# Gathers of four experts for 32 tokens, accumulated slab by slab in four column groups

## The chip, the cores and the metric

The kernel runs on one core of one Trainium2 chip. The time is the device time of one execution in microseconds. Work is spread over five engines, each with its own instruction stream: TensorE (PE; PEld is its weight load), VectorE (DVE), ScalarE (ACT), GpSimd (POOL) and SyncE (SP, which only issues DMAs here). They wait for each other on semaphores. The core's 16 DMA engines carry what SP and POOL issue.

## What is computed

One step of a decoder layer for 1024 prompt tokens and 64 sample tokens (1088 in all, 1024 channels, float32): two recurrent branches (S5 and RG-LRU), their merge, a mixer of looked-up experts, a gated embedding and norms. The change touches the mixer alone:

```
q = (tb @ w_q).reshape(PEER_BLOCK, PEER_HEADS, 2, KEY_HALF)
s = jnp.einsum('thsk,hsnk->thsn', q, sub_keys)
sv, si = lax.top_k(s, PEER_TOPK)                       # 16 best of 128 keys, for each half
cand = sv[:, :, 0, :, None] + sv[:, :, 1, None, :]     # 256 pairs
top_s, pos = lax.top_k(cand, PEER_TOPK)
idx = ...                                              # expert = key0 * 128 + key1
g = jax.nn.softmax(top_s, axis=-1)
act = jax.nn.gelu(jnp.einsum('thkd,td->thk', u_tab[idx], tb))
return jnp.einsum('thk,thkd->td', g * act, v_tab[idx])
```

Each token has 8 heads of 16 experts. An expert is one row of U (1024 numbers, for the dot product with the token) and one of V (1024 numbers, to be weighted and added), and the two lie side by side in memory as one row of 8 KB. So 1088 x 128 rows are fetched, 1.14 GB.

## The kernel before

Up to about 1410 us the kernel does the two branches, the merge, the queries and the best keys of each half. Then the expert stage begins, which the change is about. Its tokens lie in nine tiles `t` of 128 (the last has 64), and a tile in slabs of `TOK` = 64 tokens (`J` = 2, `SLABS` = 2, 17 slabs in all).

One gather (L478, on POOL) fetches 128 rows into a slot of `ring`, which has 10: two experts for each of a slab's 64 tokens, one pair of experts on the two halves of the partitions. A tile goes through its 8 heads and 8 rounds `q` of a head, and in a round through its two slabs, so a round is two gathers. `first_gather` and `round_of` number gathers and rounds.

For each gather VectorE takes the dot products of the slot's U half with `xrep` (L1513). `xrep` holds the normed tokens of a slab twice, once for each half of the partitions; SP loads it from memory in two DMAs of 64 rows to a slab (`replicas`, L393), for the next tile's slabs, into one of `REPS` = 4 buffers. For each round ScalarE takes the gelu of both gathers' dots at once (`activations`, L993), and VectorE, one round later, multiplies by the softmax weight (`coef`, L1454) and spreads the result on a diagonal (`dg`, L1459, 64 columns to a gather). TensorE then weighs the V half of both slots (`quad`, L760): for each half of 512 columns and each slab one matmul with the diagonal as weights, into rows 0 to 63 or 64 to 127 of the accumulator `acc`, which is both banks of `psC`. Each float32 matmul stands as two instructions in the trace. Only when a round is weighed are its slots free (`slot_free`), and POOL may issue the gathers that come ten later.

The accumulator of a tile starts with the residual row block x2 (L794, through the unit matrix `ident`) and is emptied by ScalarE at the end (`out`, L1000) before the next tile may start. Then come the tail steps of the finished tile, each set at a fixed round (h, q) of the next tile: squares, mean, root (the norm), `normed`, `turn` (eight transposes), `gain`, `ple` and four parts of `gate3` on TensorE (L775, L781), the sigmoid `gate`, `gated`, and the final norm and its store.

The choice of experts for two heads is a batch (four to a tile). `choose` does it on VectorE in 23 steps, of which one is put behind each gather's dot (two in the last tile), two batches ahead (`LOOK`); `softmax_exp` and `spread` on ScalarE follow at set rounds. `spread` (L985) copies indices and weights into the order of the gathers, 4 copies to a batch in a whole tile. Ahead of the first dot VectorE does the first two batches whole.

The order on every engine is written out by hand. SP's queue is, for each tile: the embedding rows pT, the store of the tile before, x2c of the next tile, and the replicas of its slabs.

Of the kernel before, what the change touches and what calls it, by code (L numbers as in the profile page):

```python
# [8 lines left out]
U32 = mybir.dt.uint32  # L9
# [19 lines left out]
J = 2  # L29
# [3 lines left out]
REPS = 4  # L33
LOOK = 2
# [26 lines left out]
def first_gather(t, h=0, q=0):  # L61

    return P * t + Q * slabs(t) * h + slabs(t) * q


def round_of(t, h, q):

    return HEADS * Q * t + Q * h + q
# [24 lines left out]
def build(nc, a):  # L93
# [45 lines left out]
    dot = put("dot", [P, 2, Q, SLABS])  # L139
    act = put("act", [P, 2, Q, SLABS])  # L140
    coef = put("coef", [P, 2, Q, SLABS])
# [9 lines left out]
    selq = put("selq", [P, 3, 2, 2, Q, SLABS])  # L151
    idxq = put("idxq", [P, 3, 2, Q, SLABS], U32)
# [81 lines left out]
    dg = put("dg", [P, 2, SLABS, TOK])  # L234
    put = region(R2 + 4096 + 18688 + 64, END)
    x3 = put("x3", [P, D])
# [46 lines left out]
    def _(sp):  # L283
# [103 lines left out]
        def replicas(t, gr):  # L387
            i = SLABS * t + gr
            if i >= REPS:
                u = i - REPS  # L390
                sp.wait_ge(g.dot_ok, first_gather(u // SLABS, HEADS - 1, Q - 1) + u % SLABS + 1)
            for j in range(J):
                sp.dma_start(xrep[TOK * j:TOK * (j + 1), i % REPS, :],  # L393
                             a["xn2_scr"][P * t + TOK * gr:P * t + TOK * (gr + 1), :]).then_inc(xrep_in[i % REPS], 16)
# [4 lines left out]
        for gr in range(slabs(0)):  # L399
            replicas(0, gr)  # L400
        sp.dma_start(x2c[:], a["x2_scr"][0:P, :]).then_inc(g.x2c_in, 16)
        for t in range(NT):
            n = rows_of(t)
            if t >= 1:
                sp.wait_ge(g.ple_mm, t)
            sp.dma_start(pT[:, :, 0:n], a["p_T"][:, :, P * t:P * t + n]).then_inc(g.pT_in, 16)
            if t >= 1:
                store(t - 1, P)
            if t + 1 < NT:
                m = rows_of(t + 1)  # L410
                sp.wait_ge(g.x2c_used, t + 1)
                sp.dma_start(x2c[0:m, :], a["x2_scr"][P * (t + 1):P * (t + 1) + m, :]).then_inc(g.x2c_in, 16)
                for gr in range(slabs(t + 1)):
                    replicas(t + 1, gr)
# [7 lines left out]
    def _(pool):  # L422
# [45 lines left out]
        for t in range(NT):  # L468
            for h in range(HEADS):
                batch = 4 * t + h // 2  # L470
                if h % 2 == 0:
                    pool.wait_ge(g.idx_ok, batch + 1)
                for q in range(Q):
                    for gr in range(slabs(t)):
                        n = first_gather(t, h, q) + gr
                        if n >= RING:
                            pool.wait_ge(g.slot_free, n - RING + 1)
                        pool.indirect_dma_start(  # L478
                            out=ring[:, n % RING, :], out_offset=None, in_=a["uv"],
                            in_offset=bass.IndirectOffsetOnAxis(ap=idxq[:, batch % 3, h % 2, q, gr:gr + 1], axis=0),  # L480
                        ).then_inc(gathered[n % RING], 16)
# [3 lines left out]
    def _(pe):  # L485
# [267 lines left out]
        def quad(t, h, q):  # L753
            n0 = first_gather(t, h, q)
            pe.wait_ge(g.diag_ok, round_of(t, h, q) + 1)
            b = q % 2
            last = h == HEADS - 1 and q == Q - 1
            for half in range(2):
                for gr in range(slabs(t)):
                    ins = nc.tensor.matmul(acc[TOK * gr:TOK * (gr + 1), 512 * half:512 * (half + 1)], dg[:, b, gr, :],  # L760
                                           ring[:, (n0 + gr) % RING, D + 512 * half:D + 512 * (half + 1)],
                                           start=False, stop=last, skip_group_check=True)
            ins.then_inc(g.slot_free, slabs(t))
# [24 lines left out]
        for t in range(NT):  # L788
            rows = rows_of(t)
            if t >= 1:  # L790
                pe.wait_ge(g.x3_ok, t)
            pe.wait_ge(g.x2c_in, 16 * t + 16)
            for half in range(2):
                ins = nc.tensor.matmul(acc[0:rows, 512 * half:512 * (half + 1)], ident[0:rows, 0:rows],  # L794
                                       x2c[0:rows, 512 * half:512 * (half + 1)], start=True, stop=False,
                                       skip_group_check=True)
            ins.then_inc(g.x2c_used, 1)
            for h in range(HEADS):
                for q in range(Q):
                    quad(t, h, q)  # L800
                    if t >= 1:
                        if (h, q) == (0, 2):
                            turn(t - 1, P)
                        if (h, q) == (1, 0):
                            ple(t - 1, P)
                        if h == 1 and q < 4:
                            gate3(t - 1, P, q)
# [7 lines left out]
    def _(sc):  # L815
# [163 lines left out]
        def spread(n):  # L979
            sc.wait_ge(g.sel_ok, n + 1)  # L980
            if n >= 3:
                sc.wait_ge(g.diag_ok, 2 * Q * (n - 2))
            for gr in range(slabs(n // 4)):
                for j in range(J):
                    ins = nc.scalar.activation(  # L985
                        selq[TOK * j:TOK * (j + 1), n % 3, :, :, :, gr],
                        sel[TOK * gr:TOK * (gr + 1)].rearrange("p i s (q j) -> p i s q j", j=J)[:, :, :, :, j], ACT.Copy)
            own(ins)
            nc.scalar.activation(idxq[:, n % 3], selq[:, n % 3, 0], ACT.Copy).then_inc(g.idx_ok, 1)

        def activations(t, h, q):
            sc.wait_ge(g.dot_ok, first_gather(t, h, q) + slabs(t))
            nc.scalar.activation(act[:, h % 2, q, 0:slabs(t)], dot[:, h % 2, q, 0:slabs(t)],  # L993
                                 ACT.Gelu_apprx_tanh).then_inc(g.act_ok, 1)

        def out(t, rows):
            sc.wait_ge(g.slot_free, first_gather(t + 1) if t < NT - 1 else T)
            if t >= 1:
                sc.wait_ge(g.y_ok, t)
            nc.scalar.activation(x3[0:rows, :], acc[0:rows, :], ACT.Copy).then_inc(g.x3_ok, 1)  # L1000

        def squares(t, rows, ready):
            if ready is None:
                sc.wait_ge(g.x3_ok, t + 1)
# [3 lines left out]
            nc.scalar.activation(xn3[0:rows, :], x3[0:rows, :], ACT.Square, accum_out=tail_s[0:rows, 0:1])  # L1008
            nc.scalar.activation(tail_s[0:rows, 3:4], x3[0:rows, 0:1], ACT.Copy).then_inc(
# [11 lines left out]
        softmax_exp(0)  # L1021
        spread(0)
        softmax_exp(1)
        spread(1)
        for t in range(NT):
            if t >= 1:
                out(t - 1, P)
            for h in range(HEADS):
# [29 lines left out]
    def _(ve):  # L1058
# [434 lines left out]
        for _ in choose(0):  # L1493
            pass
# [135 lines left out]
```

## Time and profile before

| | us |
|---|---|
| median of 3 runs (4331.61 to 4335.22) | 4334.62 |
| the profiled execution | 4337.17 |
| its span, first to last instruction | 4335.4 |
| DVE busy in the span | 2444.3 (56%) |
| PE busy | 3088.4 (71%) |
| POOL busy | 1432.2 (33%) |
| ACT busy | 622.1 (14%) |
| DMA software queue (the gathers) | 64.4% of 16 engines |
| DMA hardware queue (SP's loads and stores) | 6.0% of 16 engines |

Busy time is the time in which at least one instruction of an engine runs, over the whole span. The expert stage fills the last two thirds of it, and the shares there differ from those of the whole. The profiled execution is one execution, and the rows below are all from it.

### The profile page before, as it was taken

Reading aid. Unit: us, or ns where it says so; the run is one execution under the profiler, and the core shown is the slowest. Engines: PE = TensorE matmul, PEld = TensorE weight load, DVE = VectorE, ACT = ScalarE, POOL = GpSimd, SP = SyncE. Lnnn points to the kernel's source line nnn. Section 1 sums busy time; section 2 is a strip of 40 time slices with the busy share of each in tenths; the row PEclk is TensorE's granted clock in tenths of the full one; section 3 lists DMA queues with packets and bytes.
Section 4 is the critical chain, followed back from the end, with each engine's and each line's share of the span. In section 5 each row is a group of like instructions: output and inputs, shape, how many; then the busy total and the mean of one; then the engine's idle time right before and its main releaser. Section 6 shows DMA issues by size and latency. Waiting matters only on the chain.

```text
span 4335.4 us, 32402 instructions
## 1 busy us (share of the span) xinstructions
PE 3088.4 (71%) x9588; PEld 1263.4 (29%) x9588; DVE 2444.3 (56%) x6338; ACT 622.1 (14%) x1555; POOL 1432.2 (33%) x1506
## 2 busy tenths in 40 slices
PE   7999999999998455655655555565565565565587
PEld 5555666664565011111111111111111111111121
DVE  7266220001367766666666666666666666666674
ACT  2233310001100101111110110110110111111021
POOL 0364100000000444344444444434444434444431
PEclk9899799999999677877877887777787787787799
DMA  1111011103211899999999999999999999999985
GB/s 71 36 33 34 22 69 39 34 22 119 102 34 30 360 422 421 382 400 421 403 386 422 405 394 421 412 379 421 410 382 421 421 371 421 421 370 421 421 340 247
DMA packets 188209, 1229.25 MB, mean 284 GB/s; under 512 B 26976, under 2 KB 30560, under 8 KB 48032
## 3 DMA queue, kind: packets, MB, share of 16 engines
q0 software_dynamic: 156672, 1140.92, 64.4%
q1 hardware_dynamic: 31408, 86.82, 6.0%
q8 instruction: 55, 0.90, 0.1%
q14 instruction: 74, 0.61, 0.0%
HBM read 1212.68 MB, written 13.80 MB: 283 GB/s over the span
## 4 chain that ended last, share of the span: by engine, by line
PE 42%; DMA 35%; DVE 9%; issue 8%; POOL 3%; ACT 2%; SPq 0%; DVEq 0%; ACTq 0%; POOLq 0%
DMA ring<-in_uv,idxq 35%; PE psC L760 11%; PE psA L499 7%; PE psB L499 6%; PE psA L713 6%; POOL ring L478 3%; PE psB L781 3%; DVE ring L1513 2%; PE psC L701 2%; DVE dg L1459 1%; PE psB L701 1%; PE psC L527 1%; PE psB L731 1%; PE psA L775 1%; PE psC L617 1%
## 5 line engine op out<-in xcount | busy, mean ns | idle before, releaser
L760 PE MATMUL psC<-ring,dg 128*64 128x512 f32 x4352 | 1562.1, 829 | 1144.8 <-DVE dg L1459 1144.1
L478 POOL DMA_INDIRECT ring<-in_uv,idxq x1088 | 1248.9, 1148 | 1917.3 <-PE psC L760 1418.1
L1513 DVE CUSTOM_DVE_ANT_0 ring<-ring,xrep 128x1024 f32<-128x1024 f32 x1088 | 1331.3, 1225 | 752.8 <-DMA ring<-in_uv,idxq 752.3
L760 PEld LDWEIGHTS psC<-ring,dg 128*64 128x64 f32 x4352 | 350.7, 171 | 2339.2 <-DVE dg L1459 1818.7
L993 ACT ACTIVATE act<-dot 128x2 f32<-128x2 f32 (+1 forms) x576 | 116.2, 203 | 2174.9 <-DVE dot L1513 2174.7
L713 PE MATMUL psA<-xn2T,w_q 128*128 128x384 f32 (+1 forms) x768 | 240.0, 473 | 3.9 <-ACT xn2T L960 3.9
L463 POOL MEMSET sv<- 128x288 f32 x1 | 0.3, 338 | 619.9 <-DVE x L1325 619.9
L1459 DVE TENSOR_TENSOR dg<-eye,coef 128x128 f32<-128x128 f32 (+1 forms) x576 | 164.7, 286 | 68.8 <-PE psC L760 7.0
L713 PEld LDWEIGHTS psA<-xn2T,w_q 128*128 128x128 f32 x768 | 145.7, 191 | 92.7 <-issue 7.5
L1312 DVE TENSOR_TENSOR sgb<-psB,sgb 128x384 f32<-128x384 f32 (+1 forms) x24 | 11.4, 528 | 222.7 <-PE psB L499 222.7
L1454 DVE TENSOR_TENSOR coef<-act,selq 128x2 f32<-128x2 f32 (+1 forms) x576 | 86.1, 150 | 87.9 <-ACT act L993 87.7
L781 PE MATMUL psB<-wgate,xn3T 128*128 128x512 f32 (+1 forms) x288 | 131.5, 601 | 0.0
L499 PE MATMUL psA<-xnT,w_xb 128*128 128x384 f32 (+1 forms) x384 | 122.8, 481 | 4.2 <-DMA w_xb<-in_w_xb 3.6
L439 POOL TENSOR_TENSOR cp_t<-A,V 128x64 f32<-128x64 f32 x128 | 58.1, 454 | 202.5 <-DVE s5s L1234 150.2
L499 PE MATMUL psA<-xnT,w_ga 128*128 128x384 f32 (+1 forms) x384 | 118.3, 469 | 0.0
L499 PE MATMUL psB<-xnT,w_gb 128*128 128x384 f32 (+1 forms) x384 | 118.3, 469 | 0.0
L499 PE MATMUL psA<-xnT,w_gp 128*128 128x384 f32 (+1 forms) x384 | 118.3, 469 | 0.0
L499 PE MATMUL psB<-ybT,w_yb 128*128 128x384 f32 (+1 forms) x384 | 118.3, 469 | 0.0
L1306 DVE TENSOR_TENSOR mg<-psB,sga 128x384 f32<-128x384 f32 (+1 forms) x24 | 11.4, 528 | 148.9 <-PE psB L499 148.9
L1350 DVE MAX8 svh<-psB 128x8 f32<-128x128 f32 x144 | 29.9, 280 | 107.0 <-PE psB L731 107.0
L1513 DVE DVE_READ_ACCUMULATOR2_ANT dot<- 128x1 f32 x1088 | 90.0, 83 | 0.0
L499 PEld LDWEIGHTS psA<-xnT,w_xb 128*128 128x128 f32 x384 | 74.7, 196 | 51.4 <-issue 5.3
(286 smaller groups left out, 2920.9 us busy)
## 6 DMA issues: line engine op xcount, KB each, us to landing
ring<-in_uv,idxq POOLq DMA_INDIRECT x1088, 12.6
xrep<-xn_scr SPq DMA_DIRECT2D x34, 256.0 KB, 16.8
w_q<-in_w_q SPq DMA_DIRECT2D x16, 512.0 KB, 3.3
w_xb<-in_w_xb SPq DMA_DIRECT2D x8, 512.0 KB, 3.3
w_gb<-in_w_gb SPq DMA_DIRECT2D x8, 512.0 KB, 3.4
w_ga<-in_w_ga SPq DMA_DIRECT2D x8, 512.0 KB, 3.3
w_gp<-in_w_gp SPq DMA_DIRECT2D x8, 512.0 KB, 3.4
w_yb<-in_w_yb SPq DMA_DIRECT2D x8, 512.0 KB, 3.4
```

The costliest lines, as they stand in the source:

```text
L439: own(nc.gpsimd.tensor_tensor(cp_t[:], A8[:], prev.unsqueeze(1).broadcast_to([P, 2, 2, PAIRS]), ALU.mult))
L478: pool.indirect_dma_start(out=ring[:, n % RING, :], out_offset=None, in_=a["uv"], in_offset=bass.IndirectOffsetOnAxis(ap=idxq[:, batch % 3 ...
L499: ins = nc.tensor.matmul(ps[:, c, 0:width], w[:, k, cols], moving[:, k, o:o + width], start=(k == 0), stop=(k == n - 1))
L527: ins = nc.tensor.matmul(psC[:, j % 2, :], xnT[:, k, j:TP:STEP], wxa[:, k, :], start=(k == 0), stop=(k == KD - 1))
L701: ins = nc.tensor.matmul(ps[0:n, half, :], mgT[:, k, P * t:P * t + n], wout[:, k, 512 * half:512 * (half + 1)], start=(k == 0), stop=(k == ...
L713: ins = nc.tensor.matmul(psA[:, c, 0:n], w_q[:, s, k, :], xn2T[:, k, o:o + n], start=(k == 0), stop=(k == KD - 1))
L760: ins = nc.tensor.matmul(acc[TOK * gr:TOK * (gr + 1), 512 * half:512 * (half + 1)], dg[:, b, gr, :], ring[:, (n0 + gr) % RING, D + 512 * h ...
L781: ins = nc.tensor.matmul(psB[0:rows, half, :], xn3T[:, k, 0:rows], wgate[:, k, 512 * half:512 * (half + 1)], start=(k == 0), stop=(k == KD ...
L993: nc.scalar.activation(act[:, h % 2, q, 0:slabs(t)], dot[:, h % 2, q, 0:slabs(t)], ACT.Gelu_apprx_tanh).then_inc(g.act_ok, 1)
L1454: mark(v.tensor_tensor(coef[:, h % 2, q, 0:m], act[:, h % 2, q, 0:m], selq[:, (4 * t + h // 2) % 3, 1, h % 2, q, 0:m], ALU.mult))
L1459: v.tensor_tensor(dg[:, q % 2, 0:m, :], eye[:].unsqueeze(1).broadcast_to([P, m, TOK]), coef[:, h % 2, q, 0:m].unsqueeze(2).broadcast_to([P ...
L1513: ins = v.tensor_tensor_reduce(ring[:, n % RING, 0:D], ring[:, n % RING, 0:D], xrep[:, i % REPS, :], 1.0, 0.0, ALU.mult, ALU.add, dot[:, h ...
```

## The change

A slab has 32 tokens (`J` = 4, `TOK` = 32, `Q` = 4, `SLABS` = 4 in a tile, 34 in all), and a gather fetches four experts for each of them. The number of gathers and their bytes stay (32 gathers to a slab, 1088 in all). The gathers now run slab by slab: all heads of one slab, then the next slab.

- The diagonal has 32 columns, and V is weighed in four quarters of 256 columns. Quarter c goes to rows 32c to 32c+31 of one bank of `psC`, so a slab's sum of 32 x 1024 fills one bank as 128 x 256. Slabs take the two banks in turn. `begin` starts a slab with the residual through `ident`, and `out` empties it in four pieces.
- Activation, weight and diagonal are made for each gather by itself, one gather behind the dot, and each gather's slot is released by itself.
- `xrep` has two buffers and holds a slab four times, in four DMAs of 32 rows, loaded one slab ahead.
- Indices and weights of a whole tile are kept (two tiles' buffers). All four batches of a tile are chosen during the tile before, one step behind each gather, and the first tile's four ahead of the first dot. `spread` has 16 copies to a batch in a whole tile. The slots of `softmax_exp` and `spread` are named by rounds of a tile (`EXP_AT`, `SPREAD_AT`).
- The tail steps of a tile lie in the first two slabs of the next one, and x3 has two buffers.

```diff
-J = 2
+J = 4
+GATHERS = HEADS * Q
+QW = D // SLABS
+REPS = 2
+EXP_AT = (7, 19, 31, 43)
+SPREAD_AT = (13, 25, 37, 49)
...
+        def replicas(slab):
+            if slab >= REPS:
+                sp.wait_ge(g.dot_ok, GATHERS * (slab - REPS + 1))
             for j in range(J):
+                sp.dma_start(xrep[TOK * j:TOK * (j + 1), slab % REPS, :],
+                             a["xn2_scr"][TOK * slab:TOK * (slab + 1), :]).then_inc(xrep_in[slab % REPS], 16)
...
+        def begin(slab):
+            t, rows = slab // SLABS, rows_of(slab // SLABS)
+            if slab >= 2:
+                pe.wait_ge(g.x3_ok, slab - 1)
+            pe.wait_ge(g.x2c_in, 16 * t + 16)
+            lo = TOK * (slab % SLABS)
+            for c in range(SLABS):
+                ins = nc.tensor.matmul(psC[TOK * c:TOK * (c + 1), slab % 2, 0:QW], ident[0:rows, lo:lo + TOK],
+                                       x2c[0:rows, QW * c:QW * (c + 1)], start=True, stop=False, skip_group_check=True)
+            ins.then_inc(g.x2c_used, 1)
+
+        def weigh(slab, r):
+            for i in range(2):
+                n = GATHERS * slab + 2 * r + i
+                pe.wait_ge(g.diag_ok, n + 1)
+                for c in range(SLABS):
+                    ins = nc.tensor.matmul(psC[TOK * c:TOK * (c + 1), slab % 2, 0:QW], dg[:, r % 2, i, :],
+                                           ring[:, n % RING, D + QW * c:D + QW * (c + 1)], start=False,
+                                           stop=(2 * r + i == GATHERS - 1), skip_group_check=True)
+                ins.then_inc(g.slot_free, 1)
...
+        for slab in range(slabs_to(NT)):
+            t = slab // SLABS
+            begin(slab)
+            for r in range(GATHERS // 2):
+                weigh(slab, r)
+                if t >= 1 and slab % SLABS == 0:
+                    if r == 6:
+                        turn(t - 1, P)
+                    if r == 8:
+                        ple(t - 1, P)
+                    if 9 <= r < 13:
+                        gate3(t - 1, P, r - 9)
...
+        def activations(slab, r):
+            for i in range(2):
+                sc.wait_ge(g.dot_ok, GATHERS * slab + 2 * r + i + 1)
+                nc.scalar.activation(act[:, r % 4, i:i + 1], dot[:, r % 4, i:i + 1], ACT.Gelu_apprx_tanh).then_inc(g.act_ok, 1)
...
+        def out(slab):
+            sc.wait_ge(g.slot_free, GATHERS * (slab + 1))
+            for c in range(SLABS):
+                ins = nc.scalar.activation(x3[lo:lo + TOK, t % 2, QW * c:QW * (c + 1)],
+                                           psC[TOK * c:TOK * (c + 1), slab % 2, 0:QW], ACT.Copy)
+            ins.then_inc(g.x3_ok, 1)
...
+        def diagonals(slab, r, i):
+            ve.wait_ge(g.act_ok, n + 1)
+            mark(v.tensor_tensor(coef[:, r % 4, i:i + 1], act[:, r % 4, i:i + 1],
+                                 selq[:, t % 2, 1, slab % SLABS, h, q:q + 1], ALU.mult))
+            if n >= 4:
+                ve.wait_ge(g.slot_free, n - 3)
+            v.tensor_tensor(dg[:, r % 2, i], eye[:], coef[:, r % 4, i:i + 1].broadcast_to([P, TOK]),
+                            ALU.mult).then_inc(g.diag_ok, 1)
...
+                    v.tensor_tensor_reduce(ring[:, n % RING, 0:D], ring[:, n % RING, 0:D], xrep[:, slab % REPS, :], 1.0, 0.0,
+                                           ALU.mult, ALU.add, dot[:, r % 4, i:i + 1]).then_inc(g.dot_ok, 1)
+                    next(ahead, None)
                     if before is not None:
                         diagonals(*before)
+                    before = (slab, r, i)
+                if t >= 1 and slab % SLABS == 0:
+                    if r == 3:
+                        mean(t - 1, P, g.ss3_ok, g.ms3_ok)
+                    if r == 5:
+                        normed(t - 1, P)
+                    if r == 7:
+                        gain(t - 1, P)
```

## Rows read from the trace of the kernel before

**Rows 1.** The page's strip of 40 equal slices: DMA share in tenths, GB/s.

```profile
DMA  1111011103211899999999999999999999999985
GB/s 71 36 33 34 22 69 39 34 22 119 102 34 30 360 422 421 382 400 421 403 386 422 405 394 421 412 379 421 410 382 421 421 371 421 421 370 421 421 340 247
```

**Rows 2.** Windows (us): length, each engine's busy time, granted clock, DMA share, GB/s.

```profile
1440.00:1740.00 300.00, 169.93 (x476) 37.57 (x478) 202.64 (x482) 30.22 (x108) 136.72 (x118) 0.75 1.01 421
...
1427.80:4291.60 2863.80, 1726.83 (x4757) 421.74 (x4758) 1882.34 (x4511) 369.73 (x1112) 1247.35 (x1087) 0.78 0.99 404
...
1760.00:1860.00 100.00, 70.83 (x202) 20.08 (x198) 67.37 (x162) 20.73 (x47) 40.83 (x37) 0.81 0.93 374
...
3780.00:3880.00 100.00, 68.15 (x200) 19.88 (x196) 65.89 (x159) 20.52 (x46) 41.94 (x37) 0.85 0.95 378
...
4140.00:4200.00 60.00, 49.68 (x108) 15.54 (x106) 36.36 (x101) 14.56 (x35) 18.62 (x17) 0.98 0.75 274
```

**Rows 3.** Waits of VectorE: total us, times, longest us.

```profile
DVE coef L1454 <- ACT act L993: 87.7, 8, 15.8
...
DVE tail_s L1464 <- ACT tail_s L1009: 49.4, 10, 5.8
...
DVE xn3T L1475 <- PE psA L490: 29.2, 9, 4.8
```

**Rows 4.** DMA queues from 1858 to 1890 us: packets, MB, share of 16 engines.

```profile
q0 software_dynamic: 1308, 9.54, 81.7%
q1 hardware_dynamic: 608, 2.10, 19.7%
```

**Rows 5.** DMA issues: count, KB of one, median us from issue to landing.

```profile
ring<-in_uv,idxq POOLq DMA_INDIRECT x1088, 12.6
...
xrep<-xn_scr SPq DMA_DIRECT2D x34, 256.0 KB, 16.8
...
w_ya<-in_w_ya SPq DMA_DIRECT2D x8, 256.0 KB, 2.6
...
xr<-in_x SPq DMA_DIRECT2D x1, 256.0 KB, 3.6
...
M<-Ksb SPq DMA_DIRECT2D x1, 256.0 KB, 4.8
```

**Rows 6.** Timeline of TensorE: start, length, line, count; steady rounds, last gathers, gate.

```profile
1482.08 3.68 PE L760 MATMUL psC<-ring,dg 128*64 128x512 f32 x8 [1.29 <-DVE dg L1459]
...
1511.96 1.94 PE L760 MATMUL psC<-ring,dg 128*64 128x512 f32 x8 [1.39 <-DVE dg L1459]
...
4286.30 1.93 PE L760 MATMUL psC<-ring,dg 128*64 128x512 f32 x4 [0.56 <-DVE dg L1459]
...
4293.72 3.65 PE L760 MATMUL psC<-ring,dg 128*64 128x512 f32 x8 [0.52 <-DVE dg L1459]
...
4310.15 13.90 PE L781 MATMUL psB<-wgate,xn3T 128*64 128x512 f32 x32
```

**Rows 7.** Timeline of VectorE in the last tile: two dots in a row.

```profile
4178.82 1.22 DVE L1513 CUSTOM_DVE_ANT_0 ring<-ring,xrep 128x1024 f32<-128x1024 f32 x1
...
4180.36 1.22 DVE L1513 CUSTOM_DVE_ANT_0 ring<-ring,xrep 128x1024 f32<-128x1024 f32 x1
```

**Rows 8.** Timeline at the start of the expert stage.

```profile
1412.54 0.43 DVE L1397 TENSOR_TENSOR cand<-sv 128x256 f32<-128x256 f32 x1 [0.21 <-DVE exs L1374]
...
1423.69 0.42 DVE L1397 TENSOR_TENSOR cand<-sv 128x256 f32<-128x256 f32 x1
...
1423.80 0.95 ACT L985 ACTIVATE selq<-sel 64x32 f32<-64x32 f32 x4 [5.38 <-DVE sel L1446]
...
1425.96 1.15 POOL L478 DMA_INDIRECT ring<-in_uv,idxq  x1 [317.56 <-ACT idxq L989]
...
1435.25 1.29 DVE L1513 CUSTOM_DVE_ANT_0 ring<-ring,xrep 128x1024 f32<-128x1024 f32 x1
...
1436.17 1.28 ACT L993 ACT_TABLE_LOAD   x1
```

More of the change, by code:

```diff
@@ L32 @@
 SLABS = P // TOK
-REPS = 4
-LOOK = 2
+GATHERS = HEADS * Q
[3 more added lines that the diff above has]
+SPREAD_AT = (13, 25, 37, 49)
 EPS = 1e-6
@@ L467, in _ @@
         pool.wait_ge(g.x2_out, 16 * NT)
-        for t in range(NT):
+        for slab in range(slabs_to(NT)):
+            t = slab // SLABS
             for h in range(HEADS):
-                batch = 4 * t + h // 2
-                if h % 2 == 0:
-                    pool.wait_ge(g.idx_ok, batch + 1)
+                if slab % SLABS == 0 and h % 2 == 0:
+                    pool.wait_ge(g.idx_ok, 4 * t + h // 2 + 1)
                 for q in range(Q):
[L474 to L481, printed above, removed]
+                    n = GATHERS * slab + Q * h + q
+                    if n >= RING:
+                        pool.wait_ge(g.slot_free, n - RING + 1)
+                    pool.indirect_dma_start(
+                        out=ring[:, n % RING, :], out_offset=None, in_=a["uv"],
+                        in_offset=bass.IndirectOffsetOnAxis(ap=idxq[:, t % 2, slab % SLABS, h, q:q + 1], axis=0),
+                    ).then_inc(gathered[n % RING], 16)
     @block.tensor
@@ L751, in _ @@
         scores(HEADS - 1, 1)
[L753 to L763, printed above, removed]
+        def begin(slab):
[17 more added lines that the diff above has]
+                ins.then_inc(g.slot_free, 1)
         def turn(t, rows):
@@ L787, in _ @@
         pe.wait_ge(g.wp_in, 16)
[L788 to L807, printed above, removed]
+        for slab in range(slabs_to(NT)):
+            t = slab // SLABS
+            begin(slab)
[8 more added lines that the diff above has]
+                        gate3(t - 1, P, r - 9)
         turn(NT - 1, TS)
@@ L1489, in final @@
             ve.wait_ge(g.v_g, count[0])
-            v.scalar_tensor_tensor(xn3[0:rows, :], x3[0:rows, :], tail_s[0:rows, 2:3], gfin[0:rows, :], ALU.mult,
+            v.scalar_tensor_tensor(xn3[0:rows, :], x3[0:rows, t % 2, :], tail_s[0:rows, 2:3], gfin[0:rows, :], ALU.mult,
                                    ALU.mult).then_inc(g.y_ok, 1)
-        for _ in choose(0):
-            pass
-        for _ in choose(1):
-            pass
+        for n in range(4):
+            for _ in choose(n):
+                pass
         ve.wait_ge(g.y_out, 16)
```

208 lines of the change are left out of this document (90 added, 118 removed).

## The prediction

> **What bounds the kernel now.** Start at the strip of 40 slices [rows 1]: from slice 14 on, that is from about 1410 us to the end, the DMA engines stand at 90% or more and move some 421 GB/s, with a dip every third slice. That is the expert stage: 1088 gathers of 1 MiB (128 rows of 8 KB). Next the windows [rows 2]. In 300 us of undisturbed gathers TensorE is busy for 170 us, VectorE for 203, ScalarE for 30, while the DMA share is 1.01 at 421 GB/s: the transfers themselves are the bound, one gather per 1.0486 MB / 0.421 = 2.49 us. Over the whole stage (2863.8 us, 1140.92 MB of gathers) the gathers alone would need 1140.92 / 0.421 = 2710 us, so 154 us are lost. Only this loss and the bytes beside the gathers can change the time; the other engines matter where they let the queue run empty.
>
> The loss has two parts. (a) Eight stretches with a hungry queue, one where each token tile hands over to the next, and a longer one in the last tile: seven windows of 90 to 100 us run at 374, 380, 390, 379, 378, 377 and 378 GB/s, which against 421 costs 11.2, 9.7, 7.4, 9.0, 9.2, 9.4 and 10.2 us = 66 us, and the window 4140 to 4200 at 274 GB/s costs 21: together 87 us [rows 2]. The waits say why [rows 3]: at the start of each tile VectorE stands some 5 us for the mean of squares (ScalarE must first empty the accumulator, which needs the last matmul of the old tile) and 3 us for the transposed tile; in the last tile it waits up to 15.8 us for ScalarE. (b) What SP loads beside the gathers: in 32 us at each tile 9.54 MB of gathers and 2.10 MB of others go over [rows 4], so the gathers lose 32 - 9.54 / 0.421 = 9.3 us; six such windows lose 9.0 to 9.3, the seventh, with half the replicas, 6.1: 61 us. The other 6 us are small loads and the ramp, and stay.
>
> **The change part by part.** *Bytes beside the gathers.* The y store, x2c and pT stay. In those 32 us y and x2c, 0.52 MB each, cost 1.25 us each at the full 421 GB/s; the rest, 9.2 - 2.5 = 6.7 us, belongs to the replicas of two slabs: 3.34 us for a slab of 0.52 MB (two copies of 64 rows). A slab now has 32 tokens and four copies of 32 rows, the same 0.52 MB, but there are 34 slabs instead of 17. Before, the first four slabs are loaded ahead of the gathers and 13 beside them; after, two and 32. At 3.34 us that is 19 x 3.34 = +63.5 us.
> The trace shows no copy of this kind to 32 partitions. The bounds are from landing times [rows 5]: 256 KB take 2.6 us to 128 partitions (w_ya), 3.6 to 64 (the last xr), 4.8 to 16 (M), so the extra over the full width is 1.0 us at 64 and 2.2 at 16. The low end is no extra, 1.25 us a slab: 32 x 1.25 - 13 x 3.34 = -3 us. The high end is the extra of 16 partitions, 1.25 + 2.2 x 2.09 = 5.85 us a slab: +144. I take the replicas' own 3.34, the row of the same load with the same 4 KB packets.
> [...]
>
> *The stalls (a).* The accumulator alternates between two banks, so `begin` waits for an `out` that is a slab old, and mean, normed and gain come at rounds 3, 5 and 7, well after what they need. A gather's slot is also free sooner. Before, a pair waits for its second gather (2.5 us), for the next pair's dots (5), then 1 for weight and diagonal and 1.9 to 3.7 for the matmuls: some 12 of the ring's 10 x 2.49 = 24.9 us, which leaves the 12.6 us from issue to landing that the rows show [rows 5]. After, a slot waits for one more dot: 2.5 + 1.2 + 0.9 + about 1.5, some 6 to 7 us, so about 18 us stand in the queue and a stall must be longer than that to reach the DMA. Late next is TensorE in the gate: eight instructions of the gate are 8 x 13.90 / 32 = 3.5 us per round of two gathers [rows 6], beside two gathers' weighing, under a round's 4.98 us at full clock. I leave 4 us of the 87, with 0 to 25 as bounds (none, or the whole of one of the last tile's kind): -83 us.
>
> *VectorE.* The last tile shows the new rhythm, one gather at a time: from dot to dot 4180.36 - 4178.82 = 1.54 us with coef and diagonal [rows 7]. A `choose` has 23 steps in 11.15 us [rows 8], 0.49 each, and one goes with a gather: 2.03 us under 2.49. It is hidden by the transfer; without that cover it would cost nothing up to 2.49. Four tail steps (0.9 to 2.5 us each) go into the slack of the same slab, 32 x 0.46 = 15 us.
>
> *TensorE.* Per gather four column groups of 32 and 256 columns stand where two matmuls of 512 in one group of 64 stood. Two groups side by side do two gathers in 1.94 us at full clock; with one group a single gather takes 1.93 [rows 6]: groups overlap. Bounds for one gather: 0.7 us with four at once, 1.93 with none at once. Both are under 2.49, so 0. [...]
>
> *ScalarE.* One activation per gather (0.2 us), 16 copies instead of 4 per spread (0.95 x 4 = 3.8 us), four pieces in `out`: 5 us at most in a row. The weight needed next is asked for 5.4 us after the last one (two gathers and a step), so 0.
>
> *Start.* Four `choose` instead of two run before the first dot: 2 x 11.15 = 22.3 us, first dot at 1457.6 instead of 1435.25 [rows 8]. The first spread has 12 more copies, so gathers start 2.9 us later; the ring's ten last 24.9 us, from about 1430.7 to 1455.6. The last spread (to 1461.3), the table load (1.28), activation, diagonal, matmul and the next issue (1.9 us from issue to first data, as 1425.96 to the window's start at 1427.8) bring data again at about 1467: 11.4 us of empty queue. Together +14.
>
> *End.* The last two gathers' matmuls took 3.65 us, in one group [rows 6]; in four they take 1.4 to 2.6, -1.5, and `out` in four pieces gives back 0.5: -1.
>
> Sum: +63.5 - 83 + 14 - 1 = -6.5 us. The profiled execution took 4337.2 us (span 4335.4 and 1.8 around it), 2.6 above the median of the runs, 4334.6; so 4331 profiled and 4328 for the median. A measurement here tells 0.2% (8.7 us) from no change; the forecast lies inside that.
>
> **The rivals.**
> 1. *The replicas cost near the full rate* (1.25 to 2.5 us a slab), because eight packets per engine come alone and not in sixteens. For: x2c and y pass without extra. Against: a slab's pattern of packets is the same, and the slab of [rows 4] is already 3.34. Then -70 to -33: 4264 to 4301.
> 2. *The replicas to 32 partitions are dearer* (slower). Place: SP's four copies per slab, beside the gathers. From 3.54 us a slab the change gains nothing, from 3.82 it is slower by 0.2%; at 4.4 to 5.85 it gives +27 to +74: 4362 to 4409. For: fewer partitions land later [rows 5]. Against: two halvings, 64 to 16, raise the extra only 2.2-fold.
> 3. *The hunger stays*: the deeper queue doesn't come about, or VectorE, with 2.03 of 2.49 us, falls behind at the gate and the tail. Half to all of the 87 us stay, +37 to +80: 4371 to 4415. Against: the last tile's 1.54 us.
> 4. *The column groups don't overlap*: 1.93 us a gather, and in the gate 2 x 1.93 + 3.5 = 7.4 us per round for five rounds, 12 us late, inside the 18 in queue: nothing in most tiles, at most +10.
>
> **How the numbers follow.** Forecast (replicas 2.5 to 4.4 us a slab) 0.58, its own range 4301 to 4365; rival 1 0.15, rival 2 0.13, rival 3 0.11, rival 4 0.03. Of the forecast about 0.43 lies below -8.7, 0.35 within, 0.22 above. Faster: 0.58 x 0.43 + 0.15 = 0.40; within: 0.58 x 0.35 + 0.02 = 0.22, and rounding and rival 4 make it 0.23; slower: 0.58 x 0.22 + 0.24 = 0.37. The range 4285 to 4390 leaves out the better half of rival 1 and the upper parts of 2 and 3, some 2 in 10.
>
> **What would show it.** Ring landing at about 18 us instead of 12.6; no dip where tiles meet and in the last tile (windows at 415 to 421 outside the replicas); a dip of 5 to 6 us in each slab, worth 3.3 us; xrep at 136 loads of 128 KB; first dot near 1457 and an empty DMA before 1467; VectorE near 2.0 us a gather, idle for the ring. It is wrong if a slab's dip is worth under 2.5 or over 4.4 us, or if windows at tile joins stay under 400 GB/s.

## The result: 1.1% slower

The changed kernel takes 4383.16 us, the median of 4 runs (4381.86 to 4383.45); the kernel before took 4334.51 in the same comparison (4331.61 to 4335.22). The ratio is 1.0113, 95% interval 1.0095 to 1.013: 48.6 us slower. The forecast was 4328 us with a range of 4285 to 4390; the time lies inside the range and on the wrong side. Its nearest rival was the third, that the hunger stays (4371 to 4415), though not by the way that rival named.

### The profile after

The strip of the changed kernel, DMA share and GB/s, answers to [rows 1]:

```profile
DMA  1111021112200899999999999999999999999995
GB/s 71 35 32 34 22 73 34 38 40 99 101 29 30 341 408 413 414 403 413 401 407 406 403 403 400 403 398 413 403 392 409 404 396 412 406 389 414 404 399 222
```

The deep dips are gone (before 370 to 386 in six slices and 340 near the end; now only the stage's first and last slices are under 389), but so are the slices at 421: 20 of the 25 between stand at 400 to 414. Windows of the same kernel, columns as in [rows 2]: an undisturbed stretch, the whole stage from first data to last, three stretches where tiles meet, and the start.

```profile
1640.00:1690.00 50.00, 21.42 (x160) 4.02 (x160) 36.54 (x107) 11.05 (x44) 22.70 (x20) 0.50 1.01 421
...
1431.80:4339.60 2907.80, 1327.69 (x9336) 306.73 (x9336) 1972.24 (x5527) 581.84 (x2130) 1348.44 (x1087) 0.54 1.00 402
...
2100.00:2200.00 100.00, 56.43 (x355) 16.86 (x352) 69.53 (x198) 17.70 (x61) 46.86 (x38) 0.62 1.00 397
...
3140.00:3240.00 100.00, 58.12 (x368) 18.14 (x368) 71.65 (x208) 23.69 (x75) 45.87 (x38) 0.64 0.99 385
...
4180.00:4280.00 100.00, 59.36 (x368) 17.77 (x368) 62.25 (x165) 20.80 (x61) 51.32 (x38) 0.62 1.00 401
...
1455.00:1460.00 5.00, 0.00 (x0) 0.00 (x0) 4.67 (x13) 1.40 (x7) 0.00 (x0) 0.50 0.53 221
1460.00:1465.00 5.00, 0.40 (x4) 0.20 (x8) 3.09 (x9) 4.05 (x14) 0.00 (x0) 0.50 0.00 0
1465.00:1470.00 5.00, 2.84 (x24) 0.41 (x16) 4.90 (x19) 0.61 (x3) 2.23 (x3) 0.50 0.48 143
```

The stage grew from 2863.8 to 2907.8 us, 44 of the 45.9 us by which the span grew (4335.4 to 4381.3). Quiet gathers still run at 421. Where tiles meet the DMA share is 0.99 to 1.00 and yet 385 to 401 GB/s move; a slab's replicas in such a window account for some 10 GB/s. The share counts a packet (one 8 KB row of a gather, as a rule 0.31 us) as busy for as long as it lasts, and some last long: from 1500 to 4300 us 182 packets take over 1 us by the trace's packet records, 7 in 10 of them the first of a gather on their DMA engine, where chance would give 1 in 8. That fits engines that wait and are counted as busy.

DMA issues on the page, answering to [rows 5], and one slab's replicas from 1866 to 1882 us, answering to [rows 4]:

```profile
xrep<-xn_scr SPq DMA_DIRECT2D x136, 128.0 KB
ring<-in_uv,idxq POOLq DMA_INDIRECT x1088, 19.8
```

```profile
q0 software_dynamic: 719, 5.24, 89.3%
q1 hardware_dynamic: 192, 0.52, 11.7%
```

A gather now takes 19.8 us from issue to landing, 7 more than before. In the 16 us of the slab the gathers lose 16 - 5.24 / 0.421 = 3.55 us, for a load that at full rate takes 1.25. About half of it is the load's own packets, 11.7% of 16 us = 1.9; the other half is that the gathers' packets last longer beside them, 89.3% = 14.3 us for what takes 12.4 at 421 GB/s.

The last row to look at is the end of the gathers, two windows before and one after, the same columns:

```profile
4282.00:4288.00 6.00, 4.89 (x11) 1.07 (x9) 3.96 (x9) 0.41 (x2) 0.00 (x0) 1.00 1.01 421
4288.00:4291.60 3.60, 2.49 (x6) 0.66 (x6) 2.16 (x8) 0.40 (x2) 0.00 (x0) 1.00 0.53 221
```

```profile
4330.00:4336.00 6.00, 2.37 (x20) 0.60 (x24) 3.70 (x12) 0.61 (x3) 0.00 (x0) 0.50 0.06 26
```

Before, all DMA engines end within 3.6 us. After, the share stands at 0.06 from 4330 until the last byte at 4339.6: 0.06 is one of 16, so 15 engines are done and one goes on alone for 10 us, at its usual 26 GB/s. The experiments show why that engine is late, and what its lag costs. The same lag can be counted in the middle of the stage: bytes that are in against gathers whose dot has begun (a gather is 1.0486 MB and complete only when its slowest engine is done). Queue rows and dots up to 2070 us, before and then after:

```profile
q0 software_dynamic: 35877, 261.32, 98.8%
...
L1513 DVE CUSTOM_DVE_ANT_0 ring<-ring,xrep x247: 1200/1226/1290, 1435.3 to 2067.6; 128x1024 f32<-128x1024 f32 x124
```

```profile
q0 software_dynamic: 34515, 251.42, 96.7%
...
L1521 DVE CUSTOM_DVE_ANT_0 ring<-ring,xrep x235: 1215/1225/1229, 1459.2 to 2069.2; 128x1024 f32<-128x1024 f32 x118
```

Before, 249.2 gathers' bytes are in and 247 dots have begun: 2.2 apart. After, 239.8 and 235: 4.8 apart. If the late share is one engine's, as at the end, nearly half of the ring's ten slots hold gathers that wait for one DMA engine. At 1520 us the changed kernel's gap was still 1.4; it grows through the first tile and then stays.

### The profile page after: what moved, and what is told of

Its sections match the earlier page's. It is cut to its first block, busy times and chain, and to the rows that moved or that the text cites. A ratio compares the mean times of both kernels' runs of the same rounds, so it can differ in the third digit from the quotient of the medians.

```text
span 4381.3 us, 44817 instructions
## 1 busy us (share of the span) xinstructions
PE 2682.3 (61%) x14176; PEld 1146.0 (26%) x14176; DVE 2536.9 (58%) x7364; ACT 838.3 (19%) x2591; POOL 1533.5 (35%) x1506
## 4 chain that ended last, share of the span: by engine, by line
DMA 51%; PE 33%; DVE 8%; issue 5%; ACT 1%; SPq 0%; POOL 0%; DVEq 0%; ACTq 0%; POOLq 0%
DMA ring<-in_uv,idxq 51%; PE psA L497 7%; PE psB L497 6%; PE psA L711 5%; PE psC L767 3%; PE psB L788 2%; PE psC L699 2%; PE psB L699 1%; PE psA L782 1%; PE psC L525 1%; PE psB L729 1%; DVE dn L1275 1%; PE psC L615 1%; PE psA L632 1%; DVE dg L1470 1%
## 5 line engine op out<-in xcount | busy, mean ns | idle before, releaser
L767 PE MATMUL psC<-ring,dg 128*32 128x256 f32 x8704 | 1127.8, 613 | 1606.7 <-DVE dg L1470 1606.7
L476 POOL DMA_INDIRECT ring<-in_uv,idxq x1088 | 1350.0, 1241 | 1860.1 <-PE psC L767 1493.4
L767 PEld LDWEIGHTS psC<-ring,dg 128*32 128x32 f32 x8704 | 218.6, 137 | 2519.9 <-DVE dg L1470 2492.1
L995 ACT ACTIVATE act<-dot 128x1 f32<-128x1 f32 x1088 | 219.4, 202 | 2299.2 <-DVE dot L1521 2298.6
L1470 DVE TENSOR_TENSOR dg<-eye,coef 128x32 f32<-128x32 f32 x1088 | 209.3, 192 | 115.8 <-DVE coef L1465 3.7
L1465 DVE TENSOR_TENSOR coef<-act,selq 128x1 f32<-128x1 f32 x1088 | 161.7, 149 | 1.9 <-ACT act L995 1.9
L985 ACT ACTIVATE selq<-sel 32x16 f32<-32x16 f32 x544 | 123.1, 226 | 27.6 <-DVE sel L1452 21.7
## 6 DMA issues: line engine op xcount, KB each, us to landing
ring<-in_uv,idxq POOLq DMA_INDIRECT x1088, 19.8
```

The lines of the kernel that those rows point to most:

```text
L476: pool.indirect_dma_start(out=ring[:, n % RING, :], out_offset=None, in_=a["uv"], in_offset=bass.IndirectOffsetOnAxis(ap=idxq[:, t % 2, sl ...
L767: ins = nc.tensor.matmul(psC[TOK * c:TOK * (c + 1), slab % 2, 0:QW], dg[:, r % 2, i, :], ring[:, n % RING, D + QW * c:D + QW * (c + 1)], s ...
L985: ins = nc.scalar.activation(selq[TOK * j:TOK * (j + 1), t % 2, :, gr, 2 * b:2 * b + 2, :], sel[TOK * gr:TOK * (gr + 1)].rearrange("p i s ...
L995: nc.scalar.activation(act[:, r % 4, i:i + 1], dot[:, r % 4, i:i + 1], ACT.Gelu_apprx_tanh).then_inc(g.act_ok, 1)
L1465: mark(v.tensor_tensor(coef[:, r % 4, i:i + 1], act[:, r % 4, i:i + 1], selq[:, t % 2, 1, slab % SLABS, h, q:q + 1], ALU.mult))
L1470: v.tensor_tensor(dg[:, r % 2, i], eye[:], coef[:, r % 4, i:i + 1].broadcast_to([P, TOK]), ALU.mult).then_inc(g.diag_ok, 1)
```

## The experiments

Times are medians. The kernel before ran beside each group on the same chip, with 4336.0, 4334.2, 4336.2 and 4338.2 us in the four groups, and differences below are against that. The first theory was that TensorE's program loads hold that one engine up: queue q8 went from 38 loads of 16 KB in the stage to 73, 1.08 us each by the packet records. That all of them go over the late engine was a guess that no trace showed. By it 35 x 1.08 = 38 us would go with the halves, to about 4345 us, and the lone engine with them; with each matmul in two the time would be back at 4383 us, and in the kernel before rise to 4345 to 4373.

**V in 2 halves.** `QW = D // 2`, two column groups of 512 columns, in `begin`, `weigh` and `out`:

```
-                for c in range(SLABS):
+                for c in range(PARTS):          # PARTS = 2, QW = D // PARTS
```

> The changed kernel with V in 2 halves of 512 columns instead of 4 quarters of 256; all else as it is, one gather at a time. [...] Theory H (TensorE too late where tiles meet): two column groups take longer than four, so the hunger stays or grows: 4380 to 4400 us, the number of loads without effect.

4383.6 us, +47.7: nothing changed, though q8 fell back to 38 loads. The lone engine at the end stayed. The guess on TensorE's loads fell here; that TensorE is too late (4380 to 4400) is left standing by the time. The trace of the changed kernel speaks against it for most gathers: from 1500 to 4300 us TensorE waits 966 times, 1510.0 us in all, for VectorE's diagonal.

**Halves, each matmul in two.**

```
+                for half in range(2):
+                    for c in range(PARTS):
+                        lo = 256 * half
...
```

> As the kernel with V in 2 halves, but each matmul of 512 columns is issued as two of 256 in the same column group: same columns, same groups, 16 TensorE instructions per gather again. [...] Theory H and every theory in which column groups or columns matter: as the halves kernel, within 5 us.

4387.5 us, +51.5, with 72 loads on q8: 4 us above the halves, where the guess on TensorE's loads has 34 x 1.08 = 37.

**The kernel before, each matmul in two.**

```
-            for half in range(2):
+            for part in range(4):               # acc[..., 256 * part : 256 * (part + 1)]
```

> The kernel before with each matmul of 512 columns in the expert stage issued as two of 256: nothing else changes. [...] Theory H: no change, 4330 to 4340 us.

4336.9 us, ratio 1.0004 (0.9995 to 1.0014): no change with 72 loads on q8 instead of 38; as only TensorE's matmuls became more, they are its loads. TensorE's instructions, and how V is cut, do not bear on the time here.

**Half of the replicas.**

```
+            if slab >= REPS and slab % 2 == 1:
+                return
```

> The changed kernel with the replicas loaded for slab 1 and every even slab alone; odd slabs reuse old ones (a part of the computation is left out), so 16 slabs of 0.52 MB fewer. The price of the forecast, 3.34 us a slab: 16 x 3.34 = 53 us less, about 4330 us. If only the bytes at full rate count, 1.25 us a slab: 20 us less, about 4363 us.

4326.0 us, -10.0 against before and so 58.6 less than the change: 3.66 us a slab. That is a tenth above the forecast's price of 3.34 and three times the full rate's 1.25.

**Gathers alone, in phases.** The ring without the expert arithmetic; VectorE hands each slot back as its gather lands; idle waits on one engine at a time:

```
+        for n in range(PHASE, 2 * PHASE):       # SP; the same on ScalarE, TensorE, VectorE in later phases
+            sp.wait_ge(gathered[n % RING], 16 * (n // RING + 1))
+            for _ in range(32):
+                sp.wait_ge(g.q_mm, 1)
```

> The changed kernel up to its expert stage, then gathers alone (the expert arithmetic, the replicas and the result are left out): five phases of 200 gathers through the same ring of 10 slots, each slot given back as soon as its gather has landed, each phase started only when the one before is wholly in. In phase 1 nothing else runs; in phases 2 to 5 SP, ScalarE, TensorE and VectorE each in turn run 32 idle instructions per gather. Theory L (one DMA engine falls behind because it also carries instruction loads of engines other than TensorE, queue q14): in phase 1 all 16 DMA engines end together (a drain under 2 us), and in phases of the engines whose loads are on q14 one engine works on alone (DMA share 0.06) for 10 us or more. Theory S (one DMA engine is slower by itself): the same lone engine ends all phases, the first too, about 200 x 2.49 x 1.5% = 7 us late. Theory C (neither; it comes from what the compute engines do to SBUF or from SP's loads): no phase shows a lone engine.

In one execution the five phases took 500.6, 515.9, 525.4, 500.9 and 525.3 us for the same 200 gathers (4.46 MB of result stores, 10.6 us at 421 GB/s, fell into the third). Queue rows of phases 1, 2 and 4, and windows near the ends of phases 1, 2, 3, 4 and 5:

```profile
q14 instruction: 5, 0.04, 0.0%
...
q14 instruction: 31, 0.25, 0.1%
...
q8 instruction: 9, 0.15, 0.1%
q14 instruction: 5, 0.04, 0.0%
```

```profile
1962.00:1964.00 2.00, 0.00 (x0) 0.00 (x0) 0.00 (x0) 0.00 (x0) 0.00 (x0) 0.50 0.65 270
1964.00:1966.30 2.30, 0.00 (x0) 0.00 (x0) 0.15 (x1) 0.00 (x0) 0.00 (x0) 0.50 0.07 28
...
2472.00:2476.00 4.00, 0.00 (x0) 0.00 (x0) 0.31 (x2) 0.00 (x0) 0.00 (x0) 0.50 0.06 27
2476.00:2480.00 4.00, 0.00 (x0) 0.00 (x0) 0.15 (x1) 0.00 (x0) 0.00 (x0) 0.50 0.06 25
2480.00:2485.00 5.00, 0.00 (x0) 0.00 (x0) 0.31 (x2) 0.00 (x0) 0.00 (x0) 0.50 0.06 26
...
3005.00:3013.50 8.50, 0.00 (x0) 0.00 (x0) 0.46 (x3) 0.00 (x0) 0.00 (x0) 0.50 0.06 25
...
3514.00:3517.50 3.50, 0.00 (x0) 0.00 (x0) 0.15 (x1) 0.00 (x0) 0.00 (x0) 0.50 0.48 199
...
4036.00:4046.00 10.00, 0.00 (x0) 0.00 (x0) 0.46 (x3) 0.00 (x0) 0.00 (x0) 0.50 0.06 25
```

With few loads the engines end within some 4 us. With idle instructions on SP, ScalarE or VectorE 24 to 26 more loads of 8 KB come over q14, and one engine goes on alone (share 0.06): for 13 us in the rows of phase 2, for 8 and 10 us in those of phases 3 and 5. With 9 loads for TensorE on q8 none does: the first 8, 1.07 us each, would make one engine 8.6 us late, and all sixteen end between 3514 and 3517.6 us. In phase 2 the price is (515.9 - 500.6) / 26 = 0.59 us a load, in phase 5, VectorE's, 24.7 / 24 = 1.03. So theory L holds for gathers alone: loading the program of SP, ScalarE or VectorE takes time from one DMA engine, which also has a sixteenth of every gather to bring (8 of the 128 rows, between two packets of 4 bytes). The packet records show such loads on the lone engine itself, where it is the only one at work (share 0.06) and each of its packets begins 3 or 4 ns before the end of the one ahead: start and length of a load on q14, and length of the row behind it, as a rule 0.31 us:

| | load at, us | load, us | next row, us |
|---|---|---|---|
| phase 2, SP | 2477.928 | 0.309 | 0.721 |
| phase 3, ScalarE | 3007.987 | 0.309 | 0.679 |
| phase 5, VectorE | 4035.449 | 0.309 | 0.851 |
| the changed kernel | 4336.739 | 0.324 | 0.968 |

**Activation, weight and diagonal for pairs.**

```
-            for i in range(2):
-                sc.wait_ge(g.dot_ok, GATHERS * slab + 2 * r + i + 1)
+            sc.wait_ge(g.dot_ok, GATHERS * slab + 2 * r + 2)     # act, coef, dg over [.., 0:2]
```

> The changed kernel with activation, weight and diagonal made for two gathers in one instruction each, as before the change (the slabs, the 4 experts per gather and the quarters stay): half as many small instructions on ScalarE and VectorE. Theory L: q14's loads in the stage fall from 89 to some 65, the lag of the one DMA engine grows at two thirds of its pace, 10 to 15 us less: 4368 to 4375 us. Theory S: the slots come free later, nothing else: 4383 to 4395 us.

4363.0 us, +28.8: 20 less than the change, more than expected. q14 has 73 loads instead of 90, so 1.2 us a load. Something besides the loads may be in it, since slots are also given back two at a time (17.4 us from issue to landing instead of 19.7, up to 2070 us).

**One replica loaded, three copied.**

```
-            for j in range(J):
-                sp.dma_start(xrep[TOK * j:TOK * (j + 1), slab % REPS, :], ...)
+            sp.dma_start(xrep[0:TOK, slab % REPS, :], ...)
+            nc.scalar.activation(xrep[TOK * j:TOK * (j + 1), slab % REPS, :],
+                                 xrep[0:TOK, slab % REPS, :], ACT.Copy)   # ScalarE, j = 1, 2, 3
```

> The changed kernel with one replica of a slab loaded (32 rows, 0.13 MB) and the other three copied from it by ScalarE in SBUF (3 copies of about 1.1 us, in rounds 9 to 11 of the slab before): three quarters of the replicas' bytes go. At the 3.57 us a slab that halving them gave, 32 x 3.57 x 3/4 = 86 us less: about 4297 us. If one DMA engine's lag takes the place of the dips, less of it: 4310 to 4340 us.

4298.7 us, ratio 0.9908 (0.9891 to 0.9925): 84 less than the change, 3.5 us a slab once more.

**The same, three choices ahead of the first dot.**

```
-        for n in range(4):
+        for n in range(3):                      # choose(3) steps beside gathers 0 to 7
```

> The same, and only three of the first tile's four choices made ahead of the first dot, the fourth beside the first eight gathers: first dot near 1448 instead of 1459 us, no empty queue at the start: 11 to 13 us less than the kernel with the copies alone.

4295.1 us (4282.8 to 4298.4): 3.6 less than the copies alone, not 11 to 13; by the profiled spans (4298.7 and 4292.4) 6.3. The gap itself is gone: the first dot is at 1448.1 instead of 1457.5, and in windows of 5 us from 1455 to 1475 the DMA share is 0.95 or more, where the copies alone have 0.21 and 0.00 in the first two. What of it reached the time is lost in the scatter of 15 us between the four runs.

**All three together.** The three edits above in one kernel.

> The changed kernel with the three edits together: one replica loaded and three copied by ScalarE, three choices ahead of the first dot, and activation, weight and diagonal for two gathers at a time. If they add up: 4295 us of the kernel with copies and start, less the 20 us that the pairs gave: about 4275 us (4268 to 4285).

4279.8 us, ratio 0.987 (0.9852 to 0.9887), -56.4: 17 less than without the pairs (-39.1), nearly what these gave alone.

**Idle instructions on SP, in the change and before.**

```
+                for _ in range(768):            # once per tile, after SP's last load of it
+                    sp.wait_ge(g.q_mm, 1)
```

> The changed kernel with 768 idle instructions on SP in each of 8 tiles (SP has nothing else to do then): 48 more loads on queue q14. Theory L: by the 0.59 us a load of the phase with SP's idle instructions (15.3 us for 26 loads), 48 x 0.59 = 28 us more, nothing of it hidden, since the one DMA engine has no rest: about 4411 us (4400 to 4420). Every other theory (TensorE, replicas, column groups): no change, 4383 us.

> The kernel before with the same 768 idle instructions on SP in each of 8 tiles. Theory L: the queue runs empty where tiles meet, some 10 us each, and the one DMA engine catches up its lag in that time; 6 loads, 3.5 us of lag more per tile, are mostly hidden there: 4335 to 4352 us, far less than the same edit costs the changed kernel. If the lag were paid in full here too: 4362 us.

4379.9 us, +43.8 where the change alone has +48.6, and 4339.7, ratio 1.0005 (0.9994 to 1.0015): no cost in either, with 22 and 23 more loads. These are fewer than the 48 expected, so theory L would ask for 13 us, not 28; of that nothing shows either. So theory L in this form, one DMA engine for all of q14, fell. What fits both this and the phases is L2, an inference: the program of each engine comes over a DMA engine of its own, and SP's, with next to nothing else to load, stays ahead of the last one.

**The kernel before, one replica loaded and one copied.** The same edit of the replicas with `j = 1` alone.

> The kernel before with one of a slab's two replicas loaded and the other copied from it by ScalarE: half of the bytes of 13 slabs go from beside the gathers, 13 x 3.4 / 2 = 22 us less: about 4312 us. If the loads are hidden in the empty queue where tiles meet, less of it: 4320 to 4334 us.

4315.8 us, ratio 0.9953 (0.994 to 0.9965): -20.3, as expected.

**Idle instructions on VectorE, on ScalarE, and on VectorE before.** In the loop of the dots, or ahead of the activation:

```
+                    for _ in range(8):
+                        ve.wait_ge(g.xb_mm, 1)          # sc.wait_ge for ScalarE
```

> The changed kernel with 8 idle waits (4 instructions) on VectorE per gather. Theory L2 (each engine's program is loaded over a DMA engine of its own; the busiest stream but TensorE's, VectorE's, makes its DMA engine finish every gather last, and in the changed kernel that engine never rests): 34 more loads of 8 KB on VectorE's, at 0.6 to 1.0 us each (the phases of gathers alone) 20 to 34 us more: 4403 to 4417 us. Theory E (the idle instructions make VectorE late): VectorE has 0.4 us or more idle per gather before its dot, four short instructions fit: no change, 4383 us.

> The changed kernel with the same 8 idle waits per gather on ScalarE: as many loads on q14 as with VectorE's. Theory L2: ScalarE's stream stays shorter than VectorE's (2262 + 4352 against 7872 instructions in the stage), so its DMA engine stays ahead of VectorE's: no change, 4378 to 4388 us. If all loads of q14 went over one DMA engine: 20 to 34 us more, 4403 to 4417 us.

> The kernel before with the same 8 idle waits per gather on VectorE. Theory L2: the queue runs empty for some 10 us where tiles meet, and VectorE's DMA engine catches up there; 4.3 loads, 2.6 to 4.3 us more per tile, fit into that: 4334 to 4350 us, less than half of what the same edit costs the changed kernel. If nothing is hidden: 4355 to 4368 us.

On VectorE 4418.9 us, +80.7: 32 more than the change. On ScalarE 4379.0, +40.8: nothing more. Both have 124 loads on q14, and ran on one chip. VectorE's longest wait of the kernel with VectorE's idle instructions (total us, times, longest), then the wait in the changed kernel:

```profile
DVE ring L1521 <- DMA ring<-in_uv,idxq: 820.6, 984, 3.8
```

```profile
DVE ring L1521 <- DMA ring<-in_uv,idxq: 799.5, 993, 3.9
```

VectorE waits as long as ever for its gathers to land, so theory E (VectorE late) is out: the gathers land later. It is VectorE's loads that decide, at 32 / 34 = 0.94 us each. Against the kernel with ScalarE's idle instructions, of the same group, it is 39.9 / 34 = 1.17: the groups differ by some 8 us, as the idle instructions on SP and ScalarE, at +43.8 and +40.8, come out below the change's +48.6.

The single load can be seen too. In the kernel with ScalarE's idle instructions the lag, in gathers' bytes as above, is 1.55 at 1642.3 us, 1.52 at 1647.2 and 1.92 at 1658.2, with 10, 11 and 12 loads on q14 since 1400 us:

```profile
q0 software_dynamic: 11156, 81.32, 82.7%
...
L1523 DVE CUSTOM_DVE_ANT_0 ring<-ring,xrep x76: 1216/1225/1227, 1457.7 to 1642.1; 128x1024 f32<-128x1024 f32 x76
...
q0 software_dynamic: 11438, 83.38, 83.1%
...
L1523 DVE CUSTOM_DVE_ANT_0 ring<-ring,xrep x78: 1216/1225/1227, 1457.7 to 1647.0; 128x1024 f32<-128x1024 f32 x78
...
q0 software_dynamic: 12077, 88.00, 83.9%
...
L1523 DVE CUSTOM_DVE_ANT_0 ring<-ring,xrep x82: 1216/1225/1227, 1457.7 to 1658.0; 128x1024 f32<-128x1024 f32 x82
```

The load at 1644.8 us leaves the lag as it is; the one at 1655.9 raises it by 0.4 gather. In the packet records of the kernel before, the changed one and those with pairs and idle instructions, such steps of some 0.37 gather, 0.37 x 2.49 = 0.9 us, come once in about 128 of VectorE's instructions. ScalarE's loads (here 120 of its instructions apart) and SP's in its idle kernel raise nothing, and at TensorE's the lag falls by some 0.04, as if a DMA engine other than the late one were held up. In the changed kernel the steps have added up to 4.4 to 4.7 gathers by the 250th gather or so; from there each is worn off again before long, as the other engines then wait for the late one.

In the kernel before the same edit gives 4364.6 us, ratio 1.0064 (1.0047 to 1.0081): +26.4, 0.80 a load for 33. Expected was that the empty queue at the tiles' ends hides most of it; it does not. The lag shows one part of the reason: it falls back to some 0.5 gather where tiles meet, but stops growing at 1.8 to 2.5 in the last quarter of a tile, so that the other engines wait there already. For the rest a reading that fits, and is not shown: a tile's last gathers must have landed on the late engine too before the chain to the next tile starts, so its lag is added to that chain and not covered by it.

**A leaner VectorE.**

```
-            ve.wait_ge(g.idx_ok, 4 * t + h // 2 + 1)
+            if r % Q == 0:
+                ve.wait_ge(g.idx_ok, 4 * t + h // 2 + 1)
-            if n >= 4:
-                ve.wait_ge(g.slot_free, n - 2)          # dg: 5 buffers instead of 2
```

> The kernel with copies, start and pairs, and two waits per pair fewer on VectorE (the one for the list of experts once per batch instead of once per pair; the one for a free diagonal buffer not at all, with 5 buffers instead of 2): about 1000 of 5700 instructions, 8 loads fewer. Theory L2: 5 to 8 us less than 4280: 4272 to 4276 us. Otherwise 4280 us.

4276.9 us, ratio 0.9859 (0.9842 to 0.9875): 61 us faster than before, the best of all versions. Against the three edits without it (-56.4) it is 5 us, too little to tell apart across two groups. q14 has 72 loads in the stage instead of 75: 3 fewer, not 8.

## Why the prediction was wrong

Step by step, by the profiled spans (+45.9):

- *Replicas*, +63.5 forecast. Measured by leaving out half of them and by copying three quarters: 3.5 to 3.7 us a slab. 32 x 3.6 - 13 x 3.34 = +72. Nearly right: 3.6 lies within the forecast's 2.5 to 4.4, and rivals 1 and 2 are out. By the queue rows a slab takes 3.55 us of the gathers' time with copies of 32 partitions (1866 to 1882 us, above) and 3.34 with copies of 64 [rows 4].
- *Start*, +14. First dot at 1459.2 (forecast 1457.6), first data 4 us later (1431.8 against 1427.8), an empty queue of about 10 us between 1457 and 1468 (from the three windows: 2.4 + 5 + 2.6): 14. Right.
- *End*, -1: from last data to the end of the span 43.8 us before, 41.7 after. Right; the 10 us of the lone engine lie ahead of the last data, in the stage.
- *VectorE and TensorE hidden*: 36.5 us of VectorE for 20 gathers, 1.83 each (forecast 2.03), and one gather's matmuls 1.08 us (at 2008.33 us, the granted clock 0.50). As instructions they are hidden. As bytes of program VectorE's are not.
- *The stalls*, -83. What is left for this term is 45.9 - 72 - 14 + 2 = -38. This is the step that failed, by 45 us, and with it the sum and the sign. "An empty queue where tiles meet" was read as one cause, VectorE's waits for the accumulator and the transposes [rows 3]. It held two. The waits are gone, as forecast: up to the last data the chains of 5 and 3 us do not show in VectorE's waits any more, and 19.8 us stand between issue and landing. By the packet records the DMA engines' idle time, from 1480 us to shortly before the gathers end, fell from some 59 to 18 us, counted as time of all 16. But another part of the loss, by the runs with idle instructions (0.94 us for each of 34 loads), is that engines wait for the one that loads VectorE's program, and this the change can't remove. It adds to it: one activation, weight and diagonal for each gather are more instructions, 7364 on VectorE instead of 6338 and 2591 on ScalarE instead of 1555 by the page (its first part, below), and 90 loads on q14 in the stage instead of 66.

```profile
PE 2682.3 (61%) x14176; PEld 1146.0 (26%) x14176; DVE 2536.9 (58%) x7364; ACT 838.3 (19%) x2591; POOL 1533.5 (35%) x1506
```

The price of what was added is measured, with the doubt named above: making the three for pairs takes 17 of the loads away and gives 20 us back (16 at 0.94). Without it the term would have been about -58. The other 29 us of the 87 fit the loads that were there before: if VectorE has 6338 of the 9399 instructions that the page counts for VectorE, ScalarE and POOL, then some 45 of the 66 loads, at 0.6 to 0.94 us 27 to 42. That is an estimate; no run took these loads away. Program loads are not all of what is left. At 3202.26 us `ple` (L782) holds TensorE for 6.30 us, longer than the 3.5 us a round that the forecast put in for the gate; POOL then waits 5.62 us for a slot, and for some 2 us 10 to 13 of the 16 DMA engines stand idle. The same place in the tiles holds some 11 of the 18 us.

The deeper queue came, 19.8 us for 18 forecast, and was little cover: at 2070 us 4.8 gathers of 2.49 us, 12 us of it, were what the late engine still owed, so that the others had some 8 us ahead of them. Here the time from issue to landing, 19.8 us, says how late a gather is, not how much there is to send. The signs that the prediction named show it: windows where tiles meet at 385 to 401 GB/s, not 415.

Rival 3 had the right place and amount and the wrong cause. It has the deeper queue missing or VectorE falling behind as an engine; the queue is there, and VectorE waits for the gathers before almost every dot. That the time fell into its band is luck to that extent. Two of the prediction's sums are a few us off: rival 1 begins at -73, not -70, and rival 3, with 4 of the 87 us already in the forecast, runs from +33 to +77, not from +37 to +80. The measured +48.6 lies in it either way.

## What to carry to other kernels

Where all DMA engines are full, as in this stage (share 1.00), count the program's bytes as DMA traffic. Here 34 more loads for VectorE cost 32 us, and as many for ScalarE, 22 for SP or 34 for TensorE at most 4: the DMA engine that also loads VectorE's program fell further behind, and each gather, spread over all sixteen, waits for it. Before a dip in the DMA rate is put down to a wait, compare bytes landed with transfers completed, and look at the end of the transfers, whether one DMA engine runs on alone (a share near 0.06). Copies that an idle engine can make in SBUF are worth taking off a full DMA, in either kernel: 84 us here, 20 in the kernel before.

## What the runs showed of the hardware

- Loads of VectorE's program cost 0.8 to 1.2 us of the stage each by the runs, about 0.9 by the lag's steps, and SP's 0.59 in gathers alone, for 8 KB (0.74 MB in 90 loads). A load on q14 takes its DMA engine longer than its own 0.34 us: from 1480 to 4270 us of the changed kernel, a row of 0.5 us or more, 0.97 in the median, begins as the load ends behind 76 of 85, where a row as a rule takes 0.31. For TensorE (35 loads more or fewer, under 4 us) and, beside VectorE's, for SP and ScalarE (+43.8 and +40.8 us, the change alone +48.6) the loads did not show in the time; VectorE's did.
- Why TensorE's loads, of 16 KB and 1.07 us, leave no lone engine, and which of the 16 engines serves whom, the trace does not show. That the programs of SP and ScalarE come over other engines than VectorE's is inferred: their loads cost nothing in the changed kernel and leave its lag as it is, though each makes a lone engine in gathers alone.
- TensorE's granted clock in the stage fell from 0.78 to 0.54, and stood at 0.50 in the quiet stretch, where it is busy for 21.4 of 50 us; before it was busy for 170 of 300 us at 0.75. The halves kernel has 0.77 over its span, the changed one 0.67, and both take the same time.
